# Attention of an encoder layer: each unit's values product directly behind the next unit's scores

## What was changed

In the list of steps, the values products that are ready are put between the scores and the transposes of the probabilities instead of behind the transposes. Where a step has no scores, they stand directly behind the log-sum row. Only TensorE's order changes by it: VectorE takes no part in "values", ScalarE takes none in "transposes".

```diff
             if v is not None:
                 acts.append(("scores", v))
+            acts += [("values", w) for w in ready]
             if u is not None:
                 acts.append(("transposes", u))
                 transposed.append(u)
-            acts += [("values", w) for w in ready]
```

## The program it belongs to

```python
# dilated windows: 12 heads of 64, in 3 groups with dilations 1, 4 and 16
s = jnp.einsum("bdnqhe,bdnkhe->bdnhqk", qb, kw).astype(jnp.float32) * (E ** -0.5)
s = jnp.where(valid[None, None, :, None], s + bias, NEG_INF)
lse = jax.nn.logsumexp(s, axis=-1)
p = jnp.exp(s - lse[..., None]).astype(v.dtype)
o = jnp.einsum("bdnhqk,bdnkhe->bdnqhe", p, vw)
...
w = jax.nn.softmax(jnp.stack(lses, axis=0), axis=0)
o = jnp.sum(w[..., None] * jnp.stack(outs, axis=0).astype(jnp.float32), axis=0)
# memory: 4 heads of 128, 256 memory tokens for each set of tokens
s = jnp.einsum("bshe,bmhe->bhsm", q, k).astype(jnp.float32) * (XATT_HEAD_DIM ** -0.5)
p = jax.nn.softmax(s, axis=-1).astype(v.dtype)
o = jnp.einsum("bhsm,bmhe->bshe", p, v)
```

## The kernel as it stood

| What | Before |
|---|---|
| Time, median of 3 runs | 2422.08 us (2421.08 to 2423.45) |
| Span of the profiled execution | 2416.1 us |
| Own time of TensorE's matrix products | 2315.1 us, 96% |
| VectorE / ScalarE / GpSimd busy | 1207.4 / 924.1 / 499.6 us |
| Mean granted TensorE clock | 0.982 of full speed |
| TensorE idle before the values product of the windows (L1090), until the log-sum copy (L892) | 10.2 us, 10 times |
| The same, put down to issue | 26.9 us, 80 times (weight loads) |
| TensorE idle before the transposes (L1071), until GpSimd's scaled probabilities (L769) | 1.1 us, twice |
| Window unit at 264 us: start of its transposes (264.49) to start of its values product (265.08) | 0.59 us |
| Window units, first and last values product start | 158.5 and 570.2 us |
| Memory units, first and last values product start | 607.4 and 648.0 us |

### Profiler output for the unedited kernel

How to read it: one execution, slowest core, us unless ns; L and a number is a source line. 1 busy time by engine, 2 the same in 40 slices (tenths; PEclk the granted TensorE clock), 3 DMA queues, 4 the chain that set the end, 5 groups by cost and what they waited for, 6 DMA issues and landing times. The chain is left out here.

```text
span 2416.1 us, 36722 instructions
## 1 busy us (share of the span) xinstructions
PE 2315.1 (96%) x14401; PEld 2035.2 (84%) x14401; DVE 1207.4 (50%) x1814; ACT 924.1 (38%) x1492; POOL 499.6 (21%) x312
## 2 busy tenths in 40 slices
PE   7999998999999999999999999699999999999997
PEld 5877775666888888888878788599999999999997
DVE  6444445544433330100154635876767767766764
ACT  6433433433500001211130233355555555555552
POOL 0011101110300000000000014224543444443442
PEclk9999998999999999999999999899999999999999
DMA  6300000001011112222246565588888888888882
GB/s 194 103 27 27 24 22 18 26 19 44 18 44 35 35 35 79 90 87 78 91 159 183 189 200 188 181 270 266 277 276 265 266 271 265 275 279 264 266 277 42
DMA packets 342680, 347.57 MB, mean 144 GB/s; under 512 B 13185, under 2 KB 323201, under 8 KB 342017
## 3 DMA queue, kind: packets, MB, share of 16 engines
q1 hardware_dynamic: 329248, 314.02, 40.9%
q0 software_dynamic: 12672, 31.46, 5.0%
q10 hardware_dynamic: 608, 0.00, 0.0%
HBM read 302.46 MB, written 42.99 MB: 143 GB/s over the span
## 5 line engine op out<-in xcount | busy, mean ns | idle before, releaser
L2571 PE MATMUL bank_pair<-tokens_hi_lo,ehi 128*128 128x320 f32 x2048 | 532.9, 347 | 4.8 <-issue 2.7
L2572 PE MATMUL bank_pair<-tokens_hi_lo,elo 128*128 128x160 f32 x2048 | 483.4, 236 | 0.0
L2572 PEld LDWEIGHTS bank_pair<-tokens_hi_lo,elo 128*128 128x128 f32 x2048 | 391.7, 191 | 0.0
L2571 PEld LDWEIGHTS bank_pair<-tokens_hi_lo,ehi 128*128 128x128 f32 x2048 | 385.0, 188 | 5.4 <-issue 5.4
L2321 ACT ACTIVATE ehi<-eraw 128x2048 fp32r<-128x2048 f32 x189 | 358.8, 1907 | 69.6 <-PE bank_pair L2572 66.5
L2392 DVE TENSOR_TENSOR elo<-eraw,ehi 128x2048 fp32r<-128x2048 f32 x142 | 333.5, 2349 | 24.6 <-ACT ehi L2321 19.7
L2294 POOL TENSOR_TENSOR elo<-eraw,ehi 128x2048 fp32r<-128x2048 f32 x47 | 236.3, 5027 | 379.0 <-ACT ehi L2321 378.9
L2571 PE MATMUL bank_pair<-hidden_hi_lo,ehi 128*128 128x320 f32 x1024 | 265.3, 346 | 0.0
L2572 PE MATMUL bank_pair<-hidden_hi_lo,elo 128*128 128x160 f32 x1024 | 241.3, 236 | 0.0
L1401 PE MATMUL bank_pair<-hT_hi,whi 128*128 128x512 f32 (+1 forms) x576 | 204.0, 354 | 1.2 <-PEq L1191 1.2
L1402 PE MATMUL bank_pair<-hT_lo,whi 128*128 128x512 f32 (+1 forms) x576 | 204.0, 354 | 0.0
(11 more groups left out here) (301 smaller groups left out, 4080.4 us busy)
## 6 DMA issues: line engine op xcount, KB each, us to landing
eraw<-in_w_eg SPq DMA_DIRECT2D x64, 1024.0 KB, 6.5
eraw<-in_w_eu SPq DMA_DIRECT2D x64, 1024.0 KB, 5.8
eraw<-in_w_ed SPq DMA_DIRECT2D x64, 1024.0 KB, 5.8
raw<-in_w_in SPq DMA_DIRECT2D x64, 512.0 KB, 4.2
scratch_g<-sig SPq DMA_DIRECT2D x24, 640.0 KB, 3.5
sig<-scratch_g SPq DMA_DIRECT2D x24, 512.0 KB, 3.6
wbr<-in_w_bc SPq DMA_DIRECT2D x16, 384.0 KB, 4.6
xt<-in_x SPq DMA_DIRECT2D x10, 512.0 KB, 4.1
```

Of the source, the lines that this page charges most:

```text
L2571: nc.tensor.matmul(out, wh, moving[:, k, :], start=(k == 0), stop=False)
L2572: ins = nc.tensor.matmul(out[:, HI], wl, moving[:, k, HI], start=False, stop=(k == KD - 1))
```

## On the chip

The edit hardly moved the run time (+0.3%).

The changed kernel took 2428.12 us (median of 5 runs, 2425.64 to 2431.86) against 2422.08 us (median of 5, 2419.03 to 2423.45). The ratio is 1.003, with a 95% interval from 1.0017 to 1.0042: 6.0 us, or 0.25%, slower. The profiled execution's span is 2423.9 us, at a mean granted clock of 0.984.

A forecast was written before the change was run, and what follows sets the result against it. The prediction took TensorE to bound the stretch from projections to memory units. Its terms, 5 + 2 + 3 less about 2 us for overlaps, made 8 us (0.3%) slower: 2430 us, range 2421 to 2438.

The forecast's parts named there:

- TensorE bounds the stretch, and only its own order counts: From the projections to the memory units TensorE is busy almost without a gap; only what changes its own order counts.
- Memory units: Values follow their own transposes with one score product between: 0.15 us of stall in each of some 19 units, 3 us.
- Windows, steps without scores: Twelve attention units, two ending each of six phases: transposes no longer fill the log-sum copy's wait, about 0.44 us each, 5 us.
- Windows, steps with scores: 48 attention units: values start about 0.1 us late, a change of the array's form is saved; nothing counted, 3 us either way.
- Waits for the log-sum copy that already stood: Attention units where TensorE already waited for this copy, 10 times, partly the same units: hidden transposes come behind, some 2 us more.
- The strongest way to the other side: In 48 scoring units the saved change gives 0.15 us each, 7 to 9 us back, ending at 2416 us; chance of faster 0.08.
- Windows in all: Attention units together: 5 us from steps without scores and 2 us from standing waits, less about 2 us for overlaps.

## Afterwards

### Why the prediction was right

The forecast was 2430 us, 8 us more than before. It became 6.0 us more, and 10.3 in a second comparison. The main cause is the memory units. With each unit there TensorE turns the probabilities (the transposes), VectorE copies them out of their bank, and TensorE multiplies them with the values. A unit's values product used to come after the next unit's transposes; now it follows its own transposes with only one group of scores between. So transposes, copy and values product form one chain of 2.38 us a unit, against 2.19 us of TensorE's work before. This costs 5.0 us in the profile. With the new order in the memory units alone that stage was 5.5 us longer and the kernel 8.1 us slower. With the whole change and only a quarter of that copy 4.75 us came back, while the same short copy in the old order moved the time by only 0.5 us. The rest of the loss is in the window units, where the values product waits for the copy of the log-sum row, and the transposes no longer run during that wait.

Point by point, where a step is what TensorE does for the window units between two pieces of the projection: the log-sum row of one unit, the scores of a later one if there are any, the transposes, and the values product of the unit before:

- **TensorE bounds the stretch, and only its own order counts.** Right for the kernel before, where the short copy on VectorE changed nothing. After the change VectorE's copy is part of the path: shortening it gave 4.75 us.
- **Memory units: 0.15 us of stall in some 19 units, 3 us in all.** The mechanism was right and the term too small: it measured 5.0 us. While scores stand between, it came out well: from the first scores to the last TensorE took 44.7 us against 41.8, 2.9 us more, 0.19 us a unit. Of the 0.19 us, 0.09 lie between the transposes' start and the values' start, where the forecast had 0.15. The other 0.10 lie behind the values' start, as the values product's first weight load now waits for the copy too; the forecast did not have that. The other 2.1 us lie behind the last scores (9.88 us against 7.73). There nothing stands between transposes and values product, and the last three values products wait 0.78 us each. The forecast had no term of its own for that end.
- **Windows, steps without scores: 12 of them, 0.44 us each, 5 us.** The mechanism was right and the size too high. There are eleven such steps, as one phase ends with only one. Those with more than 128 keys lose about 0.40 us and those with 128 keys 0.19 us, together 3.6 us. With the new order in these steps alone the kernel took 3.4 us more.
- **Windows, steps with scores: nothing, 3 us either way.** Right as a sum, and for two opposite reasons. A change between kinds of product is saved, worth 0.06 to 0.18 us in steps with more than 128 keys. With 128 keys the scores are over before the log-sum row is copied, and the step loses 0.17 us or so. With the new order in these steps alone the kernel took 1.2 us more (ratio 0.9995 to 1.0012).
- **Waits for the log-sum copy that already stood: 2 us more.** This term was too large. The waits grew from 10.2 us in 10 places to 20.0 in 28, but a longer wait in place of transposes that now come behind it is not all a loss. Three steps in which VectorE was busy with other work lost 0.4 to 0.5 us each. In the profile of the changed kernel 0.4 us of each came back before the next step, because the wait for GpSimd there became shorter. In other traces it did not come back, as the clock was down behind the longer stall.
- **The strongest way to the other side, 7 to 9 us given back by the saved change in all 48 steps with scores.** It did not come: the saving exists only in the steps of two of the three groups of heads, those with more than 128 keys.
- **Windows in all, 5 us net of overlaps.** The profile after alone would say 0.2 us. In the four traces with the new order throughout the windows they took 456.9, 459.0, 460.8 and 461.4 us, 459.5 on the mean; in the three with the old order 454.6, 456.5 and 456.6, mean 455.9. That is 3.6 us, with a scatter as large. Most of the scatter goes with the clock. The part of full speed that was not granted, added up over this stretch, came to 11.2, 14.6, 17.6 and 18.2 us in the first four, and to 12.9, 15.7 and 15.9 in the other three. At like sums the new order's windows are 3.1 to 3.4 us longer, read between the neighbouring traces of either order; this is an estimate from seven traces. With the new order in the windows alone the kernel took 6.2 us more.

So the direction and the main mechanism were right. That the sum came so near is in part luck: the memory term was 2 us too small, and the window terms, 5 us net, were between 1 and 2 us too large.

What stays open is the exact share in the times: the halves alone cost 8.1 and 6.2 us, and together they cost 6.0 in one comparison and 10.3 in another. The parts of the traces that no edit touches scatter by 5.5 us, so a split of the windows' 3 to 6 us is not to be had from these times.

### What to carry to other kernels

When a product is moved ahead of another in a full engine's list, measure what then lies between producer and consumer: here the copy of 0.69 us with its handovers had a whole unit of 2.2 us to hide in, and afterwards one group of scores of 0.86 us. A step that seems free to be swapped was often the cover for a copy that runs beside it, so look at the steps in which the cover is absent (the last units, the short ones) separately from the steady state: of the 5.0 us in the memory units 2.1 came from the last three. A stretch with long stalls should be compared over several traces, since one trace of the same instructions can differ by more than the change is worth.

### What the runs showed of the hardware

The granted clock of TensorE fell around a long stall at 390 us in some executions early and in others late, with the same instructions. In one trace eight small products behind a wait of 2.25 us took 0.81 us, and the clock was 0.80 in the 4 us from 396 on; in another, behind a wait of 3.01 us, the same eight took 1.32 us and the clock was 0.50 over the whole of the 4 us from 400 on. With the new order only in window steps without scores, that step and the next were even 1.84 and 0.91 us shorter than in the trace of before, although the order there was the old one. So a piece of about 5 us in a span of 2420 is settled by when the clock falls: the windows' stretch, same instructions, took between 456.9 and 461.4 us.

A longer stall can also be where the clock falls. At about 180 and 252 us the new order made TensorE's stall 1.5 us long instead of 0.95 and 0.83. Behind the first of them the clock fell to 0.50 in one of the five traces with the new order there, behind the second in two, and in none of the four traces with the old order. Against a trace with the same stall and no fall, each cost 0.9 to 1.2 us. So few traces do not show that the longer stall is the reason.
